# Order of work in three joined norms, and constant products before an S5 output

### What does this kernel compute?

```
for i in range(DEPTH_2):
    ...
    h = _modulate(_rmsnorm(x, norm_mix_g[i]), sh1, sc1)
    ...                       # i = 0: y = _s5_mixer(h, ...)   i = 1: y = _ssd_mixer(h, ...)
    x = x + g1 * y
    h = _modulate(_rmsnorm(x, norm_mlp_g[i]), sh2, sc2)
    x = x + g2 * _sq_relu_mlp(h, mlp_w1[i], mlp_w2[i])
return _rmsnorm(x, final_norm_g)
```

### Which lines change?

In first_half_by_chunks the two products of a chunk that need only its rounded part are given to TensorE for all four banks first, and its wait for the rest comes after them. In norms 6 and 7 ScalarE rounds the first half of the weights ahead of the last square instead of behind it; in norm 5 the load of the root's table moves between its last two squares. VectorE adds the square of chunk 6 ahead of writing the last chunk of x in norms 6, 7 and 8. In the S5 loop 14 products of constants are put ahead of the outputs of state group 6 (the last but one).

```diff
--- before.py
+++ after.py
@@ -383,6 +383,7 @@
         for name, n in (("glu", KC), ("mlp0", KC), ("xbc", KC), ("z", 0), ("m2_out", M2_XC), ("mlp1", KC)):
             SPLITS[name] = 4 * (PAIRS[name][0] - PAIRS["glu"][0])
             LOWS[name] = (sum(m for _, m in LOWS.values()), n)
+        ROUNDED = {"mlp0": 4 * KC, "xbc": 5 * KC, "mlp1": 6 * KC}
 
         def rows(w):
 
@@ -747,7 +748,7 @@
 
                 pe.wait_ge(w_split, n + (2 * s + 1))
                 for c in range(4):
-                    pe.wait_ge(lo_ready, LOWS[lows][0] + c + 1)
+                    pe.wait_ge(h_ready, ROUNDED[lows] + c + 1)
                     for k in range(4):
                         if c == 0 and freed is not None:
                             pe.wait_ge(*freed(k))
@@ -757,7 +758,10 @@
                         if k == 0 and c == 0:
                             mm.then_inc(tile_used, 1)
                         nc.tensor.matmul(PS[:, bank + k, :], f32r(wlo), f32r(hi[:, c, :]), start=False, stop=False)
-                        mm = nc.tensor.matmul(PS[:, bank + k, :], f32r(w_of), f32r(lo[:, c, :]), start=False, stop=False)
+                    pe.wait_ge(lo_ready, LOWS[lows][0] + c + 1)
+                    for k in range(4):
+                        mm = nc.tensor.matmul(PS[:, bank + k, :], f32r(hi_tiles[s][:, c, k * P:(k + 1) * P]), f32r(lo[:, c, :]),
+                                              start=False, stop=False)
                 mm.then_inc(tile_used, 1)
 
             def split_tile(n, s, bank, hi, lo, freed, done, lows=None, tiles=hi_tiles, frees_last=True, by_chunks=False):
@@ -1329,9 +1333,9 @@
                     pe.wait_ge(powers_evac, 5)
                     turn_powers(6)
                 if 2 <= k <= KC + 1:
-                    if k == KC + 1:
+                    if k >= KC:
                         pe.wait_ge(u_staged, KC)
-                        keep_warm(0, 32)
+                        keep_warm(0, 32 if k > KC else 14)
                     states_to_outputs(k - 2)
                 if k >= 3:
                     outputs_turned(k - 3)
@@ -1537,8 +1541,10 @@
             def copy(out, in_):
                 return nc.scalar.activation(out, in_, ACT.Copy)
 
-            def norm_squares(src, sq, ready=None, count=0):
+            def norm_squares(src, sq, ready=None, count=0, rounded=None):
                 for c in range(KC):
+                    if rounded is not None and c == KC - 1:
+                        round_half(rounded, 0, 0)
                     if ready is not None:
                         act.wait_ge(ready, count + c + 1)
                     nc.scalar.activation(sq[:, c, :], src[:, c, :], ACT.Square).then_inc(sq_ready, 1)
@@ -1882,14 +1888,16 @@
 
             def mlp(layer, k_norm):
                 first = PAIRS[f"mlp{layer}"][0]
-                root_table(k_norm)
                 if layer == 0:
                     for c in range(KC - 2, KC):
                         act.wait_ge(glu_used, c + 1)
                         nc.scalar.activation(glu_sq[:, c, :], x[:, c, :], ACT.Square).then_inc(sq_ready, 1)
+                        if c == KC - 2:
+                            root_table(k_norm)
+                    round_half(first, 0, 0)
                 else:
-                    norm_squares(x, h, x5_ready)
-                round_half(first, 0, 0)
+                    root_table(k_norm)
+                    norm_squares(x, h, x5_ready, rounded=first)
                 norm_root(k_norm, T)
                 round_half(first, 0, 1)
                 norm_shift_rounded(k_norm, mlp_h_lo, mod2[:, layer, 3 * KC:4 * KC])
@@ -1915,8 +1923,7 @@
 
             first = PAIRS["xbc"][0]
             root_table(6)
-            norm_squares(x, h, mlp_added, 8 + 3 * KC)
-            round_half(first, 0, 0)
+            norm_squares(x, h, mlp_added, 8 + 3 * KC, first)
             norm_root(6, T)
             round_half(first, 0, 1)
             norm_shift_rounded(6, xbc_h_lo, mod2[:, 1, 0:KC])
@@ -2681,10 +2688,12 @@
                                 tt(f32r(mlp_lo[:, n, :]), mlp_lo[:, n, :], f32r(mlp_hi[:, n, :]), ALU.subtract).then_inc(mlp_split, 1)
                         else:
                             for n in range(4 * t - 8, 4 * t - 4):
+                                if last and n == KC - 1:
+                                    add_square(k_norm + 1, h, KC - 2)
                                 dve.wait_ge(mlp2_mm, i * 8 + (32 * layer + n + 1))
                                 stt(x[:, n, :], PS[:, n, :], mod2[:, layer, 5 * KC + n:5 * KC + n + 1], x[:, n, :], ALU.mult,
                                     ALU.add).then_inc(mlp_added, 1)
-                                if last and n >= 2:
+                                if last and 2 <= n < KC - 1:
                                     add_square(k_norm + 1, h, n - 1)
 
                 with dve.Fori(0, 3) as i:
@@ -2902,10 +2911,12 @@
             for s in range(2):
                 split_weights("m2_out", 4 + 2 * s, s)
             for n in range(KC):
+                if n == KC - 1:
+                    add_square(7, h, KC - 2)
                 dve.wait_ge(proj_mm, 2 * KC + n + 1)
                 stt(x[:, n, :], PS[:, n, :], mod2[:, 1, 2 * KC + n:2 * KC + n + 1], x[:, n, :], ALU.mult, ALU.add) \
                     .then_inc(x5_ready, 1)
-                if n >= 2:
+                if 2 <= n < KC - 1:
                     add_square(7, h, n - 1)
             mlp(1, 7)
             norm_scale(8, col("fin", 0, KC))
```

### What did one profiled run look like?

How to read it: one execution, slowest core, us unless ns; L and a number is a source line. 1 busy time by engine, 2 the same in 40 slices (tenths; PEclk the granted TensorE clock), 3 DMA queues, 4 the chain that set the end, 5 groups by cost and what they waited for, 6 DMA issues and landing times.

```text
span 2274.3 us, 25146 instructions
## 1 busy us (share of the span) xinstructions
PE 2165.0 (95%) x10014; PEld 1458.3 (64%) x10014; DVE 1236.2 (54%) x1750; ACT 669.7 (29%) x1013; POOL 149.1 (7%) x157
## 2 busy tenths in 40 slices
PE   7999999998999989999999999999889999999997
PEld 3544444333333336678788888887667788888886
DVE  2866853344433337983755565677784564433434
ACT  4123422110100016122423123233664423331321
POOL 0011100003200031000000000000120000000000
PEclk9999999999999999999999999999989999999999
DMA  9746465999999982212454545223423222233221
GB/s 389 291 164 212 147 256 193 422 427 425 426 427 426 427 338 77 75 56 96 149 183 164 175 156 188 75 93 130 149 94 111 74 93 74 93 102 101 92 93 56
DMA packets 108680, 438.90 MB, mean 193 GB/s; under 512 B 7439, under 2 KB 12563, under 8 KB 93353
## 3 DMA queue, kind: packets, MB, share of 16 engines
q1 hardware_dynamic: 88744, 365.65, 42.1%
q0 software_dynamic: 19840, 71.93, 8.9%
HBM read 432.67 MB, written 8.46 MB: 194 GB/s over the span
## 4 chain that ended last, share of the span: by engine, by line
PE 76%; DMA 7%; DVE 7%; ACT 4%; issue 3%; DVEq 2%; SPq 0%; POOLq 0%; POOL 0%; ACTq 0%; PEldq 0%; PEld 0%
PE PS L736 14%; PE PS L739 14%; PE PS L740 14%; PE PS L1125 7%; PE PS L833 5%; DMA work<-in_w_dn 4%; PE PS L1148 4%; PE PS L1162 2%; PE PS L962 2%; PE PS L756 2%; PE PS L760 2%; PE PS L759 2%; DMA work<-in_ada_w_2T 1%; DMA ring<-in_w_in 1%; ACT work L1962 1%
## 5 line engine op out<-in xcount | busy, mean ns | idle before, releaser
L740 PE MATMUL PS<-work_f32r,work_f32r 128*128 128x512 f32 x1440 | 560.9, 390 | 0.0
L2125 DVE TENSOR_TENSOR ring_f32r<-ring,work_f32r 128x2048 fp32r<-128x2048 f32 x100 | 227.8, 2288 | 158.1 <-ACT work_f32r L1538 157.8
L740 PEld LDWEIGHTS PS<-work_f32r,work_f32r 128*128 128x128 f32 x1440 | 270.8, 188 | 56.2
L736 PE MATMUL PS<-work_f32r,work_f32r 128*128 128x512 f32 x768 | 300.1, 391 | 2.1 <-issue 2.1
L739 PE MATMUL PS<-work_f32r,ring_f32r 128*128 128x512 f32 x768 | 299.5, 390 | 0.0
L1538 ACT ACTIVATE work_f32r<-ring 128x2048 fp32r<-128x2048 f32 x100 | 190.1, 1910 | 315.4 <-DMA ring<-in_mlp_w 246.7
L736 PE MATMUL PS<-h_f32r,work_f32r 128*128 128x512 f32 x672 | 263.4, 392 | 4.0 <-DVE norm_buf L2866 4.0
L739 PE MATMUL PS<-h_f32r,ring_f32r 128*128 128x512 f32 x672 | 261.5, 389 | 0.0
L1125 PE MATMUL PS<-work 128*64 128x512 f32 x752 | 170.6, 597 | 2.2 <-ACT work L1744 2.2
L736 PEld LDWEIGHTS PS<-work_f32r,work_f32r 128*128 128x128 f32 x768 | 144.5, 188 | 32.9 <-issue 2.7
L739 PEld LDWEIGHTS PS<-work_f32r,ring_f32r 128*128 128x128 f32 x768 | 144.6, 188 | 30.1 <-issue 0.2
(11 more groups left out here) (423 smaller groups left out, 3051.8 us busy)
## 6 DMA issues: line engine op xcount, KB each, us to landing
work<-in_w_gu SPq DMA_DIRECT2D x47, 2048.0 KB, 21.2
ring<-in_mlp_w SPq DMA_DIRECT2D x64, 1024.0 KB, 5.1
work<-in_w_dn SPq DMA_DIRECT2D x24, 2048.0 KB, 24.1
ring<-in_w_gu SPq DMA_DIRECT2D x16, 2048.0 KB, 23.6
work<-in_ada_w_2T POOLq DMA_DIRECT2D x48, 512.0 KB, 3.6
work<-in_ada_w_2T POOLq DMA_DIRECT2D x16, 1536.0 KB, 6.8
ring<-in_m_w_in SPq DMA_DIRECT2D x20, 1024.0 KB, 5.1
work<-in_w_adaT POOLq DMA_DIRECT2D x8, 2048.0 KB, 10.9
```

Of the source, the lines that this page charges most:

```text
L736: mm = nc.tensor.matmul(PS[:, bank + k, :], f32r(w_of), f32r(hi(c)), start=first and c == 0, stop=False)
L740: mm = nc.tensor.matmul(PS[:, bank + k, :], f32r(w_of), f32r(lo(c)), start=False, stop=last and c == 3)
L2125: tt(f32r(ring[:, s, at, :]), ring[:, s, at, :], f32r(tiles[s][:, at, :]), ALU.subtract).then_inc(w_split, 1)
```

### How long did it take before?

| | |
|---|---|
| median of 3 runs | 2274.3 us (2274.06 to 2276.15) |
| profiled execution, its own time | 2276.06 us |
| its span | 2274.3 us |
| TensorE busy | 2165.0 us, 95% |
| VectorE busy | 1236.2 us, 54% |
| ScalarE busy | 669.7 us, 29% |
| granted TensorE clock, 990 to 995 us, 995 to 1001, 1001 to 1004, 1004 to 1009 | 0.82, 0.50, 0.59, 1.00 |
| first product after the S5 outputs (L736) starts | 1012.13 us |
| norm 6: first product of its first half (L756), first product of the second half (L736) | 1468.47, 1479.49 us |
| norm 7: end of the last rest (L2145), first product of the second half (L736) | 1923.23, 1923.48 us |
| norm 5: the same two | 1121.66, 1121.89 us |
| norm 8: start of the sum (L784), start of the root (L1554) | 2262.58, 2263.32 us |

### Faster or slower?

About level: a run takes 0.14% less time than it did.

| | before | after |
|---|---|---|
| median of 22 runs each | 2274.09 us | 2270.93 us |
| lowest to highest | 2270.74 to 2277.31 us | 2267.89 to 2273.99 us |
| ratio after to before | | 0.9986, 95% interval 0.998 to 0.9992 |
| span of the profiled execution | 2274.3 us | 2269.7 us |
| TensorE busy | 2165.0 us | 2162.3 us |

What follows compares the result with a forecast made beforehand. The prediction took TensorE to bound the kernel, with waits for a chain over the other engines. Its terms, 1.6 + 2 x (0.9 + 0.2) + 0.2 + 0.35 = 4.35 us, gave 2270.0 us, range 2268.4 to 2272.2.

Steps and rivals of the forecast that it cites:

- The forecast of 0.9 us a norm: Norms 6 and 7: with ScalarE's rounding of weights ahead of the last square, the root starts 0.9 us earlier in each.
- Norm 8: Norm 8: summing chunk 0 ahead was to save 0.35 us.
- The S5 outputs: S5 loop, group 6: new constants fill TensorE's idle time, outputs and later constants end sooner, first product starts 1.6 us earlier.
- The new order of products: Norms 5, 6 and 7: 0.2 us each; the rest of TensorE's 1 us earlier start becomes a wait before the second half.
- Slower through the clock: Three products: new TensorE waits halve the clock, about 2 us three times; S5 gain lost too, 2277 us; chance of slower 0.03.

### Why was the prediction right in its direction and too large in its sum?

Forecast were 2270.0 us and a gain of 4.35 us; measured were 2270.93 us and 3.2 us (1.8 to 4.5 by the interval), so the time lay in the range of 2268.4 to 2272.2, and two terms of the sum were too large.

- **Main cause.** In norms 6 and 7 the root had waited for ScalarE to round weights, though its sum was there. With the rounding ahead of the last square, ScalarE starts the root 0.09 us after the sum instead of 0.88 us after it, and the next tile of products starts 0.92 us earlier, counted from the first constant product of norm 6 (30.24 us instead of 31.16). Two norms give 1.84 us, norm 8 gives 0.35 us: 2.2 of the 3.2 us, if distances inside a profile carry over to the whole. The changed kernel without the new order of products kept all of that (30.24 us as well) and was at 2270.23 us, ratio 0.9989 (0.998 to 0.9998). The kernel before with the new order and the adds, but without the rounding, kept 31.16 us to the next tile, and was at 2272.98 us, ratio 0.9993 (0.9984 to 1.0002). So without the rounding there is nothing of the 0.92 us. The forecast of 0.9 us a norm came out, but it is made up otherwise: 0.79 us are the wait for the rounding, and 0.13 us are the sum, which ends that much earlier by VectorE's adds. The prediction gave the adds nothing in these two norms. The rounding was not run without the adds.
- **Norm 8.** Adding the square of chunk 6 ahead of the last chunk was forecast at 0.35 us; the root comes 1.98 us after the start of the last chunk's update instead of 2.33. Right.
- **The S5 outputs.** The step said that the new constants keep the clock up, that the outputs of group 6 and the constants behind them end sooner, and that 1.6 us are saved. In the two profiles compared, the stage from group 6 to the first product behind takes 15.03 us instead of 16.52, so 1.5 us; the sum had let that product start with the end of the split of the weights, and it starts 0.15 us behind it. What failed is that one profile was taken for every execution. The kernel before, profiled again, took 15.04 us there without any new constants, and so did a kernel whose S5 loop was the same. In the first profile TensorE had been idle for 3.52 us and the granted clock was 0.50 from 995 to 1001 us, the lower of its two levels (1.2 GHz against 2.4). In the repeated one the clock had fallen earlier, in a projection that took 8.13 us instead of 7.03; TensorE was then idle for 2.27 us only, and the outputs took 2.00 us at the full clock. Over the whole S5 loop, from the second of its eight projections to the first product behind it, the kernel before took 125.17 and 123.93 us in its two profiles and the changed kernel 123.63: a gain of 1.5 or of 0.3 us, by the profile it is held against. The Trainium skill (TensorE: Matmul & The Clock Gate, Part 1: The HAM clock gate) says of the slow matmuls at the start of a kernel that their number is "run-variable". The stage here lies in mid-kernel, and its two profiles differ in the same way, with 15.04 and 16.52 us. With the new constants alone the kernel took 2273.48 us against 2273.77, ratio 0.9997 (0.9988 to 1.0006): less than the 1.5 us in the median, though the interval does not exclude them. How often each case comes was not measured beyond these profiles; 3.2 less 2.2 leaves about 1 us for this term, if the rest is all there is.
- **Why the stage lost time.** The 64 records of constants had ended at 1009.03 us, though VectorE's state, the input of the next outputs, was there at about 1006.9; that wait of the useful product for the filler was the loss. The half clock made it in two ways: the outputs ahead of the constants took 3.68 us instead of 2.00, and the constants 8.90 us instead of 7.31. A kernel with 20 constant products in place of 32 behind group 6, and none ahead of it, left those outputs at 3.68 us and still had 15.03 us, as its constants ended 0.4 us ahead of the state. In the repeated profile the constants were nearly as slow, 8.76 us, but the outputs ahead of them were not, and the constants ended 0.1 us after the state.
- **The new order of products.** Forecast was 0.2 us in each of norms 5, 6 and 7, with the rest of its 1 us turned into a wait ahead of the second half, which needs all eight rests. The mechanism was right and the size was off: the second half starts 0.13 us earlier (19.21 us against 19.34 without the new order) and takes 11.03 us instead of 10.90, so the next tile starts at 30.24 us in both. In norm 5, where the new order was the only gain forecast, the next tile starts 33.48 us after the first constant product instead of 33.50. So the 0.6 us of this term came out as nothing. The sum had left out what a stop costs: the first product behind the wait has 0.49 us instead of 0.39, and the next starts 0.34 us behind it instead of 0.23. The Trainium skill (TensorE: Matmul & The Clock Gate, Step-by-step: what each phase is for) says that in a stream the drain of one matmul overlaps the fill of the next and that an isolated one can't hide it; the 0.49 us behind the stop, against 0.39 in the stream, agree. That the wait is what ate the gain was shown by letting the second half wait for its chunks one at a time: the next tile came at 29.43 us, 0.8 us earlier.
- **Slower through the clock.** The prediction's way to 2277 us was that the new waits inside the products lower the clock. They lasted 0.5 us each, the rows behind them are at their full pace (0.39 us), the granted clock was 1.00 from 1476 to 1488 us, and no such loss is to be seen.

Of the 4.6 us between the two profiled spans, 0.8 us lie ahead of anything the change touches (the outputs of group 5 start at 985.99 and at 985.22 us).

### What carries over to other kernels?

Ask of each filler product not only whether it keeps the clock up but whether it ends before the useful product's input arrives: here the filler held the next outputs up for 2 us, and trimming it did as much for the stage, in a profile, as adding more ahead of it. Neither alone moved the median clear of the noise (ratios 1.0001 and 0.9997). Before a wait is moved to an earlier product, look at which product needs the whole set; the gain is limited by that one, and a stop inserted into a stream of matmuls costs 0.1 us of its own. And where the granted clock falls in a stage, take a second profile of the same kernel before the stage is priced, and compare the whole loop around it: the fall may be in another place.

### What did the runs show that was not expected?

The same S5 code loses time in different places in different executions: in one profile of the kernel before the last projection took 7.03 us and the outputs of group 6 3.68 us, in the other 8.13 and 2.00 us. The new constants do not secure the loop either: in the profile of the changed kernel with its second half by chunks, which has them, the last projection took 9.57 us and the whole loop 125.39 us, more than the 125.17 and 123.93 of the kernel before. The kernel before ranged from 2270.74 to 2277.31 us in 22 runs, more than the whole effect of this change. The stretch of the SSD mixer adds to that: from the second half of norm 6 to the first constant product of norm 7 it took 423.74 us in the kernel before and 425.73 us in the kernel with the new S5 constants alone, where its code is the same.
